# The last two blocks' experts computed densely from streamed tables, and the routing of the blocks done three at a time

**Profile.** The page is one execution under the profiler, slowest core; times in us unless marked ns, Lnnn a source line. Parts: engine busy times, 40 slices in busy tenths (PEclk is TensorE's granted clock), DMA queues, the critical chain, the costliest instruction groups (busy, mean ns, idle before and its releaser), DMA issues.

```text
span 4123.1 us, 32224 instructions
## 1 busy us (share of the span) xinstructions
PE 2406.4 (58%) x10100; PEld 1023.5 (25%) x10100; DVE 2615.0 (63%) x6102; ACT 573.2 (14%) x1183; POOL 2510.0 (61%) x2585
## 2 busy tenths in 40 slices
PE   7987798787626764454454365365455345433355
PEld 5776543373212321111111021021011011100011
DVE  5447887866798637559559558657756855954410
ACT  5324224321112200100000000000000010000000
POOL 0013466734345644777777777777777777777775
PEclk9998999888857886676677677676568767665567
DMA  5358888979778987999999999999999999999998
GB/s 220 123 189 318 311 307 320 384 290 390 289 258 326 378 318 295 414 419 419 420 419 418 418 419 411 416 419 411 413 419 412 413 420 420 411 408 419 420 420 361
DMA packets 414827, 1510.73 MB, mean 366 GB/s; under 512 B 44992, under 2 KB 54592, under 8 KB 406080
## 3 DMA queue, kind: packets, MB, share of 16 engines
q0 software_dynamic: 368640, 1342.34, 81.6%
q1 hardware_dynamic: 34176, 152.69, 9.6%
q10 hardware_dynamic: 11840, 13.63, 0.9%
HBM read 1480.70 MB, written 27.79 MB: 366 GB/s over the span
## 4 chain that ended last, share of the span: by engine, by line
DMA 31%; POOL 22%; DVE 17%; PE 16%; issue 10%; ACT 3%; DVEq 1%; SPq 0%; POOLq 0%; ACTq 0%
DMA arena<-in_u,IDX 18%; POOL arena L728 14%; DMA arena<-in_v,IDXT 9%; POOL arena L710 8%; DVE arena L1488 6%; PE ps L2230 4%; PE ps L2213 2%; PE ps L2033 2%; PE ps L2265 2%; DVE arena L1373 2%; DMA arena<-wp_scratch 1%; DVE arena L1557 1%; DVE arena L1554 1%; DVE arena L1559 1%; PE ps L2075 1%
## 5 line engine op out<-in xcount | busy, mean ns | idle before, releaser
L710 POOL DMA_INDIRECT arena<-in_u,IDX x1280 | 1280.2, 1000 | 1018.3 <-DVE arena L1488 441.5
L1488 DVE SCALAR_TENSOR_TENSOR arena<-arena,ps 128x1024 f32<-128x1024 f32 x1152 | 1382.2, 1219 | 808.8 <-DMA arena<-in_u,IDX 797.9
L2230 PE MATMUL ps<-arena,ZB 128*32 128x512 f32 x5120 | 971.7, 898 | 1365.9 <-DMA arena<-in_v,IDXT 1350.7
L728 POOL DMA_INDIRECT arena<-in_v,IDXT x1280 | 1227.3, 959 | 569.6 <-issue 361.2
L2230 PEld LDWEIGHTS ps<-arena,ZB 128*32 128x32 f32 x5120 | 194.0, 142 | 2046.2 <-issue 2030.1
L2265 PE MATMUL ps<-arena 128*128 128x512 f32 x1024 | 472.1, 616 | 29.0 <-DMA arena<-wp_scratch 27.7
L1090 ACT ACTIVATE ZB<-ACTT 128x4 f32<-128x4 f32 x320 | 62.9, 207 | 2016.8 <-PE ps L2230 2014.0
L2033 PE MATMUL ps<-arena 128*128 128x512 f32 (+1 forms) x768 | 284.7, 531 | 5.0 <-ACT arena L820 4.2
L2265 PEld LDWEIGHTS ps<-arena 128*128 128x128 f32 x1024 | 197.9, 199 | 325.3 <-issue 294.2
L1373 DVE SCALAR_TENSOR_TENSOR arena<-arena,cols 128x256 f32<-128x256 f32 (+3 forms) x480 | 250.0, 550 | 7.8 <-DVE arena L1362 1.0
L2213 PE MATMUL ps<-arena 128*128 128x512 f32 x320 | 158.9, 655 | 46.1 <-DVE arena L1467 43.1
(11 more groups left out here) (205 smaller groups left out, 2122.0 us busy)
## 6 DMA issues: line engine op xcount, KB each, us to landing
arena<-in_items SPq DMA_DIRECT2D x64, 1024.0 KB, 8.0
arena<-in_u,IDX POOLq DMA_INDIRECT x1280, 11.6
arena<-in_v,IDXT POOLq DMA_INDIRECT x1280, 10.3
arena<-in_w_out SPq DMA_DIRECT2D x20, 512.0 KB, 7.2
arena<-x_scratch SPq DMA_DIRECT2D x17, 512.0 KB, 6.5
wp_scratch<-arena ACTq DMA_DIRECT2D x16, 512.0 KB, 13.2
arena<-wp_scratch SPq DMA_DIRECT2D x16, 512.0 KB, 7.2
arena<-wp_scratch SPq DMA_DIRECT2D x2, 4096.0 KB, 32.4
```

Source lines behind the costliest of these rows:

```text
L710: g.indirect_dma_start(out=u_slot[U_SLOT[n]], out_offset=None, in_=a["u"], in_offset=bass.IndirectOffsetOnAxis(ap=IDX[b % 2][:, k:k + 1], ...
L728: g.indirect_dma_start(out=v_slot[V_SLOT[group] * GROUP + quad], out_offset=None, in_=a["v"], in_offset=bass.IndirectOffsetOnAxis(ap=IDXT[ ...
L1488: v.scalar_tensor_tensor(out=u, in0=u, scalar=1.0, in1=h_at(b), op0=ALU.mult, op1=ALU.mult, accum_out=DOT[b % 2][:, k:k + 1])\
L2230: ins = t.matmul(ACC[32 * quad:32 * quad + 32, half * BANK:(half + 1) * BANK], ZB[:, z + quad * ZW:z + quad * ZW + 32], v_slot[V_SLOT[n] * ...
```

**Timings so far.**

| what | before |
|---|---|
| time, median of 3 runs | 4115.06 us (4112.66 to 4121.28) |
| span of the profiled execution | 4123.1 us |
| busy: TensorE, VectorE, ScalarE, GpSimd | 2406.4, 2615.0, 573.2, 2510.0 us |
| bytes moved by the gathers (queue q0) | 1342.34 MB of 1510.73 MB |
| share of the 16 transfer engines' time, q0 | 81.6% |
| chain that ended last | DMA 31%, GpSimd 22%, VectorE 17%, TensorE 16% |

**Reference program.**

```
def peer(x, g_peer, w_pq, sub_keys, u_tab, v_tab):        # u_tab, v_tab: (16384, 1024)
    h = rmsnorm(x, g_peer).reshape(T, D)
    q = (h @ w_pq).reshape(T, N_PEER_HEADS, 2, D_SUBKEY)
    s = jnp.einsum('thpk,hpnk->thpn', q, sub_keys)
    sv, si = lax.top_k(s, PEER_TOPK)
    cand = ...                                            # 16 x 16 sums of the two halves
    cv, ci = lax.top_k(cand, PEER_TOPK)
    eidx = jnp.take_along_axis(cand_idx, ci, axis=-1)
    gate = jax.nn.softmax(cv, axis=-1)
    ...
    def block(args):                                      # 10 blocks of 128 tokens
        xb, idx, g = args
        ub = jnp.take(u_tab, idx, axis=0)
        vb = jnp.take(v_tab, idx, axis=0)
        act = jax.nn.gelu(jnp.einsum('td,tkd->tk', xb, ub)) * g
        return jnp.einsum('tk,tkd->td', act, vb)
```

**Patch.** Blocks 0 to 7 keep their gathers. For blocks 8 and 9, 256 tokens together, no expert is gathered. A transposed copy of the `u` table is made an input, and both tables are streamed in 128 chunks of 128 experts, 512 KB each of `u` and `v`. For each chunk TensorE forms the dots of all 128 experts with the 256 tokens, ScalarE takes the gelu, VectorE multiplies by the chunk's gates, and TensorE multiplies the result by the chunk of `v` into four banks. The gates come from one-hot matrices: with expert number 128 i + j, VectorE compares each pick's i and j with 64 and 128 keys for eight tokens at a time, and TensorE multiplies the two into the token's gate matrix (64 builds of eight tokens, 32 for each half of i). Builds and chunks are laid into windows 5 to 8. So that the gates are known by then, blocks 4 to 6 are routed in window 3 and blocks 7 to 9 in window 4, each within 6.5 turns; `h` of blocks 4 to 7 is put in memory and loaded again for its window. `u`'s ring has six slots from window 5 on, `v`'s eight throughout.

```
+ND = 2
+NG = NB - ND
+SHARED = ND * P
+EI = NK // 2
+BATCH = 8
+BUILDS = SHARED // BATCH
+ROUTED = {3: (4, 5, 6), 4: (7, 8, 9)}
+DENSE_FROM = 5
+STEPS = [step for half in range(2) for step in
+         [("build", half * BUILDS + n) for n in range(BUILDS)] + [("chunk", half * EI + n) for n in range(EI)]]
+LENGTH = {"build": 2.6, "chunk": 7.0}
+WINDOW_LENGTH = {5: 320, 6: 320, 7: 320, 8: 120}
...
+def paced(n):
+    lo = (1.5, 8, 14.5)[n]
+    at = lambda turn: lo + 0.38 * (turn - 3)
+    return {name: tuple(at(x) for x in turn) if isinstance(turn, tuple) else at(turn) for name, turn in STEADY.items()}
+PACED = [paced(n) for n in range(3)]
...
+def places():
+    whole, done, out = sum(LENGTH[kind] for kind, _ in STEPS), 0, []
+    for kind, i in STEPS:
+        at = done / whole * sum(WINDOW_LENGTH.values())
+        for w in sorted(WINDOW_LENGTH):
+            if at < WINDOW_LENGTH[w]:
+                out.append((w, at / WINDOW_LENGTH[w] * TURNS, kind, i))
+                break
+            at -= WINDOW_LENGTH[w]
+        done += LENGTH[kind]
+    return out
+PLACES = places()
+def steps_in(w):
+    return [(turn, kind, i) for window, turn, kind, i in PLACES if window == w]
...
+            def load_ut(c):
+                if c >= 4:
+                    sp.wait_ge(ua_done.sem, ua_done.at(c - 3))
+                sp.dma_start(UT[c % 4], a["ut"][c]).then_inc(ut_load[c % 4].sem, 16)
+            def load_vt(c):
+                if c >= 4:
+                    sp.wait_ge(vd_done.sem, vd_done.at(c - 3))
+                sp.dma_start(VT[c % 4], a["v"][c * P:(c + 1) * P, :]).then_inc(vt_load[c % 4].sem, 16)
...
+            for w in ROUTED:
+                for n, b in enumerate(ROUTED[w]):
+                    load_x1(b)
+                    if n == 0:
+                        sp.wait_ge(s_done, Q * b)
+                        load_final(w - 2)
+                        store_y(w - 2)
+                        load_x2(w - 1)
+                    store_x2(b)
+                    if b < NG:
+                        store_h(b)
+                    else:
+                        store_ht(b)
+                    if b == 4:
+                        load_h(4)
...
+            def take_built(n):
+                act.wait_ge(g_built.sem, g_built.at(n + 1))
+                if n == BUILDS:
+                    act.wait_ge(wm_ready.sem, wm_ready.at(EI))
+                at = n % BUILDS * BATCH
+                act.activation(GD[:, :, at:at + BATCH], bank(6 + n % 2).rearrange("p (t i) -> p i t", t=BATCH), ACT.Copy)\
+                   .then_inc(g_took.sem, 1)
+            def chunk_gelu(c):
+                act.wait_ge(ua_done.sem, ua_done.at(c + 1))
+                if c >= 4:
+                    act.wait_ge(vd_done.sem, vd_done.at(c - 3))
+                act.activation(WD[c % 4], bank(6 + c % 2)[:, 0:SHARED], ACT.Gelu_apprx_tanh)\
+                   .then_inc(wg_ready.sem, 1)
...
+            def one_hots(n):
+                half, at = n // BUILDS, n % BUILDS * BATCH
+                e, t = divmod(at, P)
+                if n == 0:
+                    v.wait_ge(gt_ready.sem, gt_ready.at(ND))
+                    v.wait_ge(keys_ready.sem, keys_ready.at(1))
+                if n >= 2:
+                    v.wait_ge(g_built.sem, g_built.at(n - 1))
+                oi, oj = (o[n % 2].rearrange("p (t i) -> p t i", t=BATCH) for o in (OI, OJ))
+                i, j, g = (x[e][:, t:t + BATCH].unsqueeze(2) for x in (IT, JT, GT))
+                v.tensor_tensor(oi, i.to_broadcast([P, BATCH, EI]),
+                                keys[:, half * EI:(half + 1) * EI].unsqueeze(1).to_broadcast([P, BATCH, EI]), ALU.is_equal)
+                v.tensor_tensor(oj, j.to_broadcast([P, BATCH, NK]),
+                                keys.unsqueeze(1).to_broadcast([P, BATCH, NK]), ALU.is_equal)
+                v.drain()
+                v.tensor_tensor(oi, oi, g.to_broadcast([P, BATCH, EI]), ALU.mult).then_inc(oh_ready.sem, 1)
+            def gate_chunk(c):
+                v.wait_ge(g_took.sem, g_took.at(BUILDS * (c // EI + 1)))
+                v.wait_ge(wg_ready.sem, wg_ready.at(c + 1))
+                v.tensor_tensor(WD[c % 4], WD[c % 4], GD[:, c % EI, :], ALU.mult).then_inc(wm_ready.sem, 1)
...
-            for b in range(2, NB):
+            for b in range(2, NG):
                 for tt in range(TT):
                     for quad in range(GROUP):
                         gather_u(b, tt * GROUP + quad)
                     gather_v(b - 1, tt)
             for tt in range(TT):
-                gather_v(NB - 1, tt)
+                gather_v(NG - 1, tt)
 
 
         @block.scalar
...
-                upto = walker(b)
+            for w in ROUTED:
+                upto = walker(w)
                 upto(1 / 3)
-                scale_acts(b - 1)
+                scale_acts(w - 1)
                 upto(2 / 3)
-                final_add(b - 2)
-                upto(2)
-                final_gain(b - 2)
-                if b + 1 < NB:
-                    attend(b + 1, upto, STEADY)
-                    route(b + 1, upto, STEADY)
+                final_add(w - 2)
+                upto(1.4)
+                final_gain(w - 2)
+                for b, at in zip(ROUTED[w], PACED):
+                    attend(b, upto, at)
+                    route(b, upto, at)
+                    keep_index(b)
+                if w == DENSE_FROM - 1:
+                    dense_gates(0)
+                    dense_gates(1)
                 upto(TURNS)
-                if b + 1 < NB:
-                    keep_index(b + 1)
-            final_add(NB - 1)
-            final_gain(NB - 1)
+            for w in WINDOW_LENGTH:
+                upto = walker(w)
+                upto(1 / 3)
+                scale_acts(w - 1)
+                upto(2 / 3)
+                final_add(w - 2)
+                for n, (turn, kind, i) in enumerate(steps_in(w)):
+                    upto(turn)
+                    if n == 4:
+                        final_gain(w - 2)
+                    if kind == "build":
+                        one_hots(i)
+                    else:
+                        gate_chunk(i)
+                upto(TURNS)
+            final_add(NG)
+            final_gain(NG)
+            final_add(NG + 1)
+            final_gain(NG + 1)
+            final_add(NG - 1)
+            final_gain(NG - 1)
...
+            def build_gates(n):
+                t.wait_ge(oh_ready.sem, oh_ready.at(n + 1))
+                if n == 0:
+                    t.wait_ge(gt_ready.sem, gt_ready.at(ND))
+                if n == BUILDS:
+                    t.wait_ge(wg_ready.sem, wg_ready.at(EI))
+                if n >= 2:
+                    t.wait_ge(g_took.sem, g_took.at(n - 1))
+                for i in range(BATCH):
+                    ins = t.matmul(bank(6 + n % 2)[:, i * EI:(i + 1) * EI], OJ[n % 2][:, i * NK:(i + 1) * NK],
+                                   OI[n % 2][:, i * EI:(i + 1) * EI], start=True, stop=True)
+                ins.then_inc(g_built.sem, 1)
+                built[0] = n + 1
+            def dense_dots(c):
+                t.wait_ge(ut_load[c % 4].sem, ut_load[c % 4].at(16 * (c // 4 + 1)))
+                if c == 0:
+                    t.wait_ge(ht_load.sem, ht_load.at(16 * ND))
+                if c % EI < 2:
+                    t.wait_ge(g_took.sem, g_took.at(BUILDS * (c // EI + 1)))
+                if c >= 2:
+                    t.wait_ge(wg_ready.sem, wg_ready.at(c - 1))
+                for k in range(KD):
+                    ins = t.matmul(bank(6 + c % 2)[:, 0:SHARED], UT[c % 4][:, k * P:(k + 1) * P],
+                                   ht[:, k, :], start=k == 0, stop=k == KD - 1)
+                ins.then_inc(ua_done.sem, 1)
+                dotted[0] = c + 1
+            def dense_sums(c):
+                t.wait_ge(wm_ready.sem, wm_ready.at(c + 1))
+                t.wait_ge(vt_load[c % 4].sem, vt_load[c % 4].at(16 * (c // 4 + 1)))
+                for e in range(ND):
+                    for half in range(2):
+                        ins = t.matmul(bank(2 + 2 * e + half), WD[c % 4][:, e * P:(e + 1) * P],
+                                       VT[c % 4][:, half * BANK:(half + 1) * BANK], start=c == 0, stop=c == NK - 1)
+                ins.then_inc(vd_done.sem, 1)
...
+                for b, at in zip(ROUTED[w], PACED):
+                    attend(b, upto, at)
                     for q in range(Q):
-                        upto(STEADY["q"][q])
-                        score(b + 1, q)
+                        upto(at["q"][q])
+                        score(b, q)
+                    upto(at["expert"][3])
+                    turn_index(b)
+                if w == DENSE_FROM - 1:
+                    turn_gates(0)
+                    turn_gates(1)
                 upto(TURNS)
-                if b + 1 < NB:
-                    turn_index(b + 1)
+            for w in WINDOW_LENGTH:
+                upto = walker(w)
+                upto(1)
```

(88 more changed lines are left out.)

219 lines of the change are left out of this document (161 added, 58 removed).

**Effect.** Change in run time: +3.7%.

The kernel with the change takes 4277.49 us (median of 4 runs, 4255.39 to 4279.74) beside 4116.09 us for the kernel before: ratio 1.0372, 95% interval 1.0344 to 1.0400. It is 3.7% slower, outside the stated range of 3915 to 4150 us and on the other side. The profiled executions have spans of 4276.8 and 4123.1 us.

A forecast was written before the change was run, and what follows sets the result against it. From block 3's dots on the kernel was taken as bound by its gathers, with transfer engines busy throughout. The terms -640 + 320 + 90 + 100 + 50 = -80 us gave 4035 us, between 3915 and 4150.

The forecast's parts named there:

- Gathers removed: Blocks 8 and 9: leaving out the gathers of two blocks takes 2 x 320 = 640 us off the path.
- tables added: Dense part: streaming both tables once, 134 MB at the gathers' rate, adds 320 us.
- builds: Gate matrices: 64 batches at some 2.6 us make ten-microsecond steps 16 us over 17 steps, adding 100 us.
- overlap: Chunks: some 1,320 us of TensorE work in about 1,500; imperfect overlap and three closing blocks add 50 us.
- The end: After the last dots: no term of its own; 50 us covered imperfect overlap and three closing blocks together.
- Three routings in a window: Windows 3 and 4: three blocks routed in each, about 350 to 365 us per window, adding 90 us for both.
- Work: Windows 3 and 4: 167 + 3 x 44 + 4 = 303 us of busy VectorE in 320 us.
- Waits for other engines: Windows 3 and 4: an estimated 15 us of waits per block in the chain between engines.
- The bound behind it: Windows 3 and 4: 303 us of busy VectorE set against 320 us, giving about 350 to 365 us with waits.
- The named danger: Routing chains wait on TensorE, windows 3 and 4 take 420 us, streams alternate with TensorE: 4200 us; slower 0.21.

**Why the prediction was wrong.**

The kernel became 3.7% slower because the two windows in which three blocks are routed took 490 and 496 us instead of 325 and 329. That is 332 us lost, where the prediction had put on 90, and all the rest gained only 171. In these windows VectorE, which takes its instructions in order, was the limit: its work and its waits for other engines filled 429 of 490 us, 50 us less of its work made the window 51 us shorter, and the window without the dense part was as long (487 us). With the routing of two of the three blocks left out there, and their products cut to one of eight row tiles, the kernel took 4102 us instead of 4277, 0.4% less than before.

**Gathers removed, tables added, builds, overlap: right in sum, the last microseconds by luck.** The prediction took off 640 us for the gathers of two blocks and put on 320 for the tables, 100 for the builds and 50 for imperfect overlap and the closing blocks: 170 us gained from window 5 on. Measured: 171. But two misses of 33 us cancel in it. Without the dense part the stretch from window 5 to the end took 1205 us instead of 1812, 607 less and not 640, since the end grew by 61 us. With the dense part it took 1641, 436 more and not 470. The builds cost nearly what was put on: their two stretches, 124 and 130 us, hold 30 and 33 dots, which take 77 and 85 us at the pace of a window of before (330 us for 128), so 92 us against 100. The transfers ran at a share of 0.96 to 1.02 in windows 5 to 7, and TensorE, at a granted clock of 0.86 to 0.94, was busy for 394 to 401 of 441 to 460 us. The Trainium skill (DMA: Bandwidth & Descriptors, Issuing engines are not separate DMA queues) says that transfers started by different engines run on the same 16 engines and interleave; the trace agrees, with 412 GB/s in window 7 for GpSimd's gathers and SyncE's streams together, where the gathers alone had 415 to 419.

**The end: within that sum, but for a reason that it did not have.** Before, 176 us pass after the last dots; after, 280, and 237 without the dense part. The kernel before had 24 slots of `v` there and the new one eight, since the gate matrix fills the place. With eight further slots taken from `u` and `h` the end took 227 us and the kernel 4227.

**Three routings in a window: the step that failed.** The prediction said that three blocks make 303 us of busy VectorE in 320 us and, with 15 us of waits per block, windows of 350 to 365 us, 90 us lost in both. That VectorE would be the limit there was right. But each term was too small, and the 90 us measured 332:
- Work: 342 us, not 303. One more routed block costs (342 - 219) / 2 = 61 us, where 44 had been taken. The dots had been priced at 1.22 + 0.08 us, 167 us for 128. But in the trace of before such pairs start 1.23 to 1.27 us apart (at 2111.27, 2112.54 and 2113.77 us), as the short read overlaps the operation before it, and the 128 dots of a window keep VectorE busy for 154 us. So too little was left for the routing.
- Waits for other engines: 87 us, 29 per block, not 15. Before, they were 17 us for one block: dots lay between the steps of the chain, and with three blocks in the window too few do. 50 of the 87 us are waits for products of TensorE.
- Waits for `u`: not in the prediction's 350 us, measured 40.
- 342 + 87 + 40 us, and 21 us of gaps between instructions, are the 490 us.

The three are tied to each other. Taking 50 us of lookup from VectorE shortened the window by 51. Cutting TensorE's products to one of eight row tiles shortened it by 31, with 46 us of waits for products gone and a third of that back elsewhere. Taking all of `u`'s gathers of block 3 from window 3 shortened it only from 490 to 474 us, so the gathers were not its limit. That also settles most of what the smaller ring could have done: in windows 3 and 4 the change leaves `u` five slots where the kernel before has seven, which the prediction does not count, and a sixth slot brought 9 us. But laying the dots into the waits for TensorE, which removes those waits, made it 547 us: in the stretch of routing that was then without dots no slot came free, the transfers fell to 27 GB/s, and the dots afterwards waited 132 us for `u`. The Trainium skill (TensorE: Matmul & The Clock Gate, Architectural detail: the array is 16× 32×32, not 1× 128×128) calls ScalarE's and VectorE's queues strict FIFOs; the trace agrees, as VectorE stands for 10.7 us before the sum behind one product (until 1719.6 us), while the block's next five dots, which then run without a wait, are still to be done.

**The bound behind it.** The prediction compared totals: 303 us of VectorE and 320 us of transfers in a window, so about 350. With two blocks per window VectorE worked 281 us and the windows still took 392 to 407 us. In 20 us slices of the longest the two alternate: in nine slices VectorE is busy for 0.85 to 0.94 of the time and the transfer share is 0.72 to 0.92, in the other twelve VectorE is at 0.44 to 0.64 and the share at 0.87 to 1.03. The larger of the two in each slice (transfers against 1.03) adds up to 379 of the 407 us, the larger of the totals is 360. With three blocks the slices give 426 of 490 us, the totals 380. So the sum over the stretches is a better bound than the totals, but it isn't the length: the rest is time in which neither of the two is full. Spreading the work of two blocks more evenly over the turns brought 8 to 16 us per window.

**The named danger.** The prediction did name these chains, waiting on TensorE's products, as the strongest way to the other side, but with 420 us per window and 4200 us in all, and together with streams that alternate with TensorE. The first is a part of what happened, of which the shortened products took back 31 us of a window; the second did not happen.

What stays open: with the routing of two blocks left out, windows 3 and 4 were still 394 and 415 us. In window 3 VectorE then worked 234 us, 15 more than in a window of before, and waited 71 us for `u`, 15 less, but 80 us for other engines and stores instead of 17. Of the 80 us 58 stand at the steps of the three attention chains, where each block has 6.5 turns for attention and routing instead of a whole window. Whether a slower pace would win them back is not shown, and neither is what seven slots of `u` would bring with two blocks per window, where VectorE waits 76 us for `u`. Of the versions tried, none with the whole computation beat the kernel before; the nearest, two blocks per window at an even pace, took 4165 us (1.0110).

**What to carry to other kernels.**

Before work is moved into a window that looks idle by shares, add up the program of the engine that will be fullest, with its waits for the other engines: an engine that works in order does nothing else while it waits. Price a routed block by the difference of two windows with and without it, waits included (here 61 us of work and, by (87 - 17) / 2, 35 of waits for other engines), and not by subtracting the other work at its instruction times. Then cut the window into stretches and ask of each whether the buffers carry the transfers across it: with the dots gathered into the waits, five slots that empty only by dots did not bridge a routing, and 132 us of waits for `u` came of it. Where a big buffer takes the place of a ring, look at the end of the kernel, where the ring had been what kept the transfers full.

**What the runs showed of the hardware.**

```profile
2693.67 3.79 PE L2763 MATMUL ps<-arena 128*128 128x64 f32 x32
2702.01 3.68 PE L2763 MATMUL ps<-arena 128*128 128x64 f32 x16 [1.28 <-DVE arena L1865]
```

The first 32 builds stretched over some 120 us, in which the granted clock went up and down between the two levels (0.69 in the mean), VectorE was busy for 115 of 124 us and the transfers ran at 286 GB/s (stretch, length, busy TensorE, weight loads, VectorE, ScalarE, GpSimd, clock, transfer share, GB/s):

```profile
2640.00:2764.00 124.00, 103.07 (x612) 81.60 (x616) 114.55 (x158) 21.55 (x41) 89.19 (x66) 0.69 0.83 286
```
